# First layer's S5 loads on ScalarE's queue: input weights behind the constants, the others behind the first exponential

### What does this kernel compute?

```python
lam = lax.complex(lam_re, lam_im)
dt = jnp.exp(log_dt)[:, None]
lam_bar = jnp.exp(lam * dt)
b_mat = lax.complex(b_re, b_im)                       # 32 groups x 64 states x 16 channels
b_bar = ((lam_bar - 1.0) / lam)[:, :, None] * b_mat
c_mat = lax.complex(c_re, c_im)                       # 32 groups x 16 channels x 64 states
...
bu = jnp.einsum('gph,blgh->blgp', b_bar, u_c)
a_cum, s = lax.associative_scan(_linear_recurrence_op, (a_elems, bu), axis=1)
states = s + a_cum * h[:, None]
y = jnp.einsum('ghp,blgp->blgh', c_mat, states).real
```

### What was edited?

The two loads of `s5_b` and the three of `s5_lam` and `log_dt` are issued right behind the constants, ahead of ScalarE's first exponential (that of the silu of `c`). The four loads of `s5_c`, `s5_d` and `s5_b_glu` are issued behind that exponential, ahead of `mod_b`, `x` and the layer norm's columns. `s5_b` has a semaphore of its own, and `v_s5_in` waits for it alone; `v_s5_cx` waits for the other four. In the second layer the six loads stay where they were. ScalarE's step for the six loads leaves its order string.

```diff
--- before.py
+++ after.py
@@ -399,7 +399,7 @@
     ("attention1", "a"): "dckbcdkdbcbkccddbcdbdccbbddcbbcdcbdbcbdcdckkdkkbckk",
     ("attention1", "pe"): "dcdcbkccbcbccdddbdbbccbbddccbbddddbddbdccccccdccccbbbbbddcbccdddddcdccckbkkccbkkkkkk",
     ("attention1", "v"): "kbccddddbbcbccdckddkbcdbcdbccddccbdbdcdcbcdbcccdbdddddcbcddcdbcbckkk",
-    ("start", "a"): "prrrrrrrpprrprrprrppppppppppppppppppppppp",
+    ("start", "a"): "prrrrrrpprrprrprrppppppppppppppppppppppp",
     ("start", "pe"): "rpppppprpprrprrrrpprrrprppprrrrppppppppppppppppppp",
     ("start", "v"): "rprrrrrrrrrrrrrrpppprrppprrpppprpprppppppppppppppppppp",
     ("out0", "a"): "xxrrwwrxxrrwwwrrwxrrxxwwwwwwwwxxxwxxxx",
@@ -1114,7 +1114,7 @@
         Y2, W1 = COF.rearrange("p (q n) -> p q n", q=4), SIF.rearrange("p (q n) -> p q n", q=4)
         s5_pe, s5_v, s5_a = signal("s5_pe"), signal("s5_v"), signal("s5_a")
         sw_pe, sw_v, sw_a = signal("s5_weights_pe"), signal("s5_weights_v"), signal("s5_weights_a")
-        s5_lam_in, s5_bc_in = signal("s5_lam_in", by=16), signal("s5_bc_in", by=16)
+        s5_lam_in, s5_b_in, s5_c_in = signal("s5_lam_in", by=16), signal("s5_b_in", by=16), signal("s5_c_in", by=16)
         P32 = HALF[1][0:32, :]
         LDT = P32[:, 31 * 128:31 * 128 + 2]
         (P_TH, P_R, P_CR, P_CI, P_A1, P_B1, P_A2, P_B2, P_A3, P_B3, P_A4, P_B4) = range(12)
@@ -1234,16 +1234,22 @@
         def job(x):
             return "job" + "".join(map(str, x))
 
-        def a_s5_in(a, l):
-            if l:
-                a.wait_ge(s5_pe, 0, "u1")
+        def a_s5_b_in(a, l):
             for dst, src in ((XBS[l][0][:, 0], w["s5_b_re"][l].rearrange("(j g) p h -> (g p) j h", g=2)),
-                             (XBS[l][0][:, 1], w["s5_b_im"][l].rearrange("(j g) p h -> (g p) j h", g=2)),
-                             (CNS[l][:, 0], w["s5_c_re"][l].rearrange("(k g) h p -> (g h) k p", k=4)),
+                             (XBS[l][0][:, 1], w["s5_b_im"][l].rearrange("(j g) p h -> (g p) j h", g=2))):
+                a.dma(dst, src).then_inc(s5_b_in)
+
+        def a_s5_c_in(a, l):
+            for dst, src in ((CNS[l][:, 0], w["s5_c_re"][l].rearrange("(k g) h p -> (g h) k p", k=4)),
                              (CNS[l][:, 1], w["s5_c_im"][l].rearrange("(k g) h p -> (g h) k p", k=4)),
                              (sm(352 + 8 * l, 4), w["s5_d"][l, :].rearrange("(q p) -> p q", p=128)),
                              (sm(356 + 8 * l, 4), w["s5_b_glu"][l, :].rearrange("(q p) -> p q", p=128))):
-                a.dma(dst, src).then_inc(s5_bc_in)
+                a.dma(dst, src).then_inc(s5_c_in)
+
+        def a_s5_in(a, l):
+            a.wait_ge(s5_pe, 0, "u1")
+            a_s5_b_in(a, l)
+            a_s5_c_in(a, l)
 
         def pe_s5_jobs(pe, l, banks, jobs):
             for x in jobs:
@@ -1303,7 +1309,7 @@
         def v_s5_in(v, l):
 
             yield
-            v.wait_ge(s5_bc_in, 6 * (l + 1))
+            v.wait_ge(s5_b_in, 2 * (l + 1))
             if l:
                 for j in range(4):
                     v.wait_ge(s5_pe, 0, f"v{j}")
@@ -1325,6 +1331,7 @@
                 yield
 
         def v_s5_cx(v, l):
+            v.wait_ge(s5_c_in, 4 * (l + 1))
             for z in range(2):
                 x = v.tt(CX[:, z], CNS[l][:, z].unsqueeze(2).broadcast_to([128, 4, 2, 64]),
                          KC[:, K_GM:K_GM + 2].unsqueeze(1).unsqueeze(3).broadcast_to([128, 4, 2, 64]), MUL)
@@ -3426,8 +3433,6 @@
 
         def a_s5_first(a):
             yield from a_s5_rows(a)
-            yield
-            a_s5_in(a, 0)
             yield from a_s5_jobs(a, 0, S5_BANKS[0], JOBS)
 
         def pe_program(pe):
@@ -3516,9 +3521,11 @@
 
         def a_program(a):
             a.dma(KC[:, :], w["consts"]).then_inc(consts_in)
+            a_s5_rows_in(a)
+            a_s5_b_in(a, 0)
             a.wait_ge(silu_v, 0, "clamped")
             a.act(sm(16, 8), sm(16, 8), ACT.Exp, scale=-1.0).then_inc(silu_a)
-            a_s5_rows_in(a)
+            a_s5_c_in(a, 0)
             a.dma(CB[0:96, 128:256], w["mod_b"].rearrange("l (j p) -> (l j) p", p=128)).then_inc(first_in)
             a.dma(X, w["x"].rearrange("o (t p) n -> p (o t) n", p=128)).then_inc(first_in)
             for at, n, src in ((0, 16, w["ln_mix_g"]), (16, 16, w["ln_mix_b"]), (32, 16, w["ln_ffn_g"]), (48, 16, w["ln_ffn_b"])):
```

### What did one profiled run look like?

How to read it: one execution, slowest core, us unless ns; L and a number is a source line. 1 busy time by engine, 2 the same in 40 slices (tenths; PEclk the granted TensorE clock), 3 DMA queues, 4 the chain that set the end, 5 groups by cost and what they waited for, 6 DMA issues and landing times.

```text
span 2775.7 us, 32431 instructions
## 1 busy us (share of the span) xinstructions
PE 2515.6 (91%) x12361; PEld 2011.3 (72%) x12361; DVE 2080.8 (75%) x2252; ACT 1461.2 (53%) x1533; POOL 18.1 (1%) x29
## 2 busy tenths in 40 slices
PE   6988688989685999999999999998888999978998
PEld 2736577777355888888888888876677887868787
DVE  6687787665875899989998998997866554875554
ACT  1221433444133787777777777774544444544543
POOL 0001000000000000000000000000000000000000
PEclk8997899999797999999999999999999999988999
DMA  7551247753141999999999999995313553503452
GB/s 243 179 163 61 93 178 253 250 200 123 47 152 61 353 351 357 356 355 356 355 360 371 374 349 354 366 342 195 105 34 105 181 185 107 188 1 107 137 182 91
DMA packets 274342, 598.12 MB, mean 215 GB/s; under 512 B 28721, under 2 KB 37247, under 8 KB 273025
## 3 DMA queue, kind: packets, MB, share of 16 engines
q1 hardware_dynamic: 252144, 580.30, 59.0%
q10 hardware_dynamic: 22034, 15.67, 2.1%
HBM read 594.87 MB, written 1.06 MB: 215 GB/s over the span
## 4 chain that ended last, share of the span: by engine, by line
PE 64%; DVE 26%; ACT 4%; issue 2%; ACTq 1%; DMA 1%; DVEq 0%; POOLq 0%
PE PS L215 62%; DVE WL L171 7%; DVE MW L171 2%; PE PS L237 2%; DVE WF L171 2%; DVE AR L171 2%; ACT WH L207 2%; ACTq L150 1%; DVE MOD L171 1%; DVE H L171 1%; DVE SMALL L182 1%; DVE HF L171 1%; DVE AR L179 1%; ACT AR L207 1%; DVE X L171 1%
## 5 line engine op out<-in xcount | busy, mean ns | idle before, releaser
L171 DVE TENSOR_TENSOR WL<-RG,WH 128x1024 fp32r<-128x1024 f32 (+1 forms) x558 | 919.4, 1648 | 370.6 <-ACT WH L207 338.2
L207 ACT ACTIVATE WH<-RG 128x1024 fp32r<-128x1024 f32 (+1 forms) x558 | 781.7, 1401 | 614.4 <-PE PS L215 559.3
L215 PE MATMUL PS<-WH,HTR 128*128 128x512 f32 (+2 forms) x2856 | 835.5, 391 | 40.2 <-DVE HTR L171 14.4
L215 PEld LDWEIGHTS PS<-WH,HTR 128*128 128x128 f32 x2856 | 539.6, 190 | 153.2 <-DVE HTR L171 15.7
L215 PE MATMUL PS<-WL,HTR 128*128 128x512 f32 (+2 forms) x1428 | 498.3, 388 | 1.1 <-DVE WL L171 1.1
L215 PE MATMUL PS<-WH,ATR 128*128 128x512 f32 x1624 | 454.6, 392 | 17.1 <-DVE WL L171 9.1
L215 PEld LDWEIGHTS PS<-WH,ATR 128*128 128x128 f32 x1624 | 303.9, 188 | 81.5 <-DVE WL L171 15.7
L215 PE MATMUL PS<-MW,HTR 128*128 128x512 f32 x1332 | 330.0, 395 | 1.2 <-DVE MW L171 0.8
L215 PEld LDWEIGHTS PS<-WL,HTR 128*128 128x128 f32 x1428 | 272.0, 191 | 55.6 <-DVE WL L171 2.4
L215 PEld LDWEIGHTS PS<-MW,HTR 128*128 128x128 f32 x1332 | 244.5, 188 | 55.5 <-DVE MW L171 7.0
L171 DVE TENSOR_TENSOR MW<-RG,MW 128x2048 fp32r<-128x2048 f32 x112 | 256.8, 2293 | 12.0 <-ACT MW L207 0.4
(11 more groups left out here) (230 smaller groups left out, 2002.2 us busy)
## 6 DMA issues: line engine op xcount, KB each, us to landing
RG<-in_moe_w_gate SPq DMA_DIRECT2D x112, 1024.0 KB, 6.7
RG<-in_moe_w_up SPq DMA_DIRECT2D x112, 1024.0 KB, 6.5
RG<-in_moe_w_down SPq DMA_DIRECT2D x112, 1024.0 KB, 6.5
RG<-in_w_ff SPq DMA_DIRECT2D x64, 1024.0 KB, 5.2
RG<-in_mod_w SPq DMA_DIRECT2D x48, 1024.0 KB, 5.3
RG<-in_w_in SPq DMA_DIRECT2D x34, 1024.0 KB, 5.6
RG<-in_w_out SPq DMA_DIRECT2D x16, 1024.0 KB, 5.1
RG<-in_ffn_w_gate SPq DMA_DIRECT2D x14, 1024.0 KB, 5.1
```

The lines of the kernel that those rows point to most:

```text
L171: return self.did(lambda: self.e.tensor_tensor(o, a, b, op))
L207: return self.did(lambda: self.e.activation(o, a, f, bias=bias, scale=scale))
L215: return self.did(lambda: self.e.matmul(o, l, r, start=start, stop=stop))
```

### What were the times without the change?

| | |
|---|---|
| time, median of 3 runs | 2778.54 us (2777.42 to 2783.44) |
| the profiled execution | 2777.45 us, span 2775.7 us |
| TensorE, VectorE, ScalarE busy | 91%, 75%, 53% of the span |
| the chain that ended last, by engine | PE 64%, DVE 26%, ACT 4%, issue 2%, ACTq 1%, DMA 1% |
| VectorE busy from 20 to 45 us | 11.22 of 25 us |
| TensorE busy from 20 to 45 us | 20.79 of 25 us |

### Faster or slower?

New time over old: 1.0027, so close to no change.

The changed kernel takes 2784.82 us (median of 20 runs, 2780.22 to 2795.94) against 2779.13 us before (20 runs, 2770.85 to 2786.59). The ratio is 1.0027, with a 95% interval of 1.0018 to 1.0037: slower by 5 to 10 us. The profiled execution took 2783.06 us, its span is 2781.3 us.

The account below looks back on a forecast made before the run. It took VectorE as the bound until 64 us: `s5_c_re`'s issue held to 25.5 us, the exponential near 33 us, rows to 53 us, input weights some 8 us late. From 2778.5 us it predicted 2786.5 us, range 2767 to 2796 us.

Parts of the forecast that it names:

- the time until which ScalarE's queue is held: ScalarE's queue at the kernel's start: the issue of `s5_c_re`, behind the `s5_b` loads, was to end near 25.5 us.
- A saving can't exceed the wait of 11.56 us, and the row arithmetic stays: VectorE before the input weights: at most its 11.56 us idle for S5 loads can go; 20.3 us of row arithmetic stay.
- The issues block ScalarE until `s5_b_re` has landed: ScalarE's early issues: constants land at 6.5 us, `s5_b_re` some 17 us later, near 23.5 us; held issue ends near 25.5 us.
- If ScalarE is held until `s5_b_im` has landed as well, the loss is nearer 15 us: Worse case for ScalarE's early issues: held until the second `s5_b` load lands too, for a loss nearer 15 us.
- The issue of `s5_c_re` is the one that is held: ScalarE's queue behind the `s5_b` loads: the issue of `s5_c_re` is held, ending near 25.5 us.
- The other issues behind it take 7.5 us (4.3 us for the last S5 loads, 3.2 us for six more): ScalarE behind `s5_c_re`: last S5 issue 4.3 us later, then six issues of 0.53 us each before the exponential.
- The exponential near 33 us, `PC` near 53 us, the input weights 8 us late: Exponential of `log_dt` near 33 us, 19 us late; rows end near 53 us; input weights start some 8 us late.

### Why was the prediction right?

The forecast was slower, 2786.5 us, 8 us above the time before that it started from; 2784.82 us was measured, 5.7 us above. The mechanism was the forecast one, and one term of its sum was mis-sized: the time until which ScalarE's queue is held (25.5 us forecast, 20.97 us measured).

**The main cause.** The two early `s5_b` loads, each of 2048 pieces of 64 bytes, make the issues on the same queue wait, and the program has put ScalarE's exponential of `log_dt` behind these issues. That exponential opens 20 us of VectorE arithmetic on rows; the result is copied into `PC`, and only then can VectorE start on the input weights, which multiply `s5_b` by it. With the change ScalarE's queue was held 6.82 us for the second of the two and 8.85 us for the load behind it, and the exponential came at 28.47 us (31.74 us in a second trace) instead of 13.50 us. The rows moved along. What the change removes, VectorE's wait of 11.56 us for the loads, is smaller than that delay: 14.97 + 0.15 - 11.46 = 3.66 us lost at the start of the input weights in the first trace, 7.1 us in the second against a second one of before. With the two `s5_b` loads issued by SyncE (from 8.96 us), the other loads back in their old places and the exponential back at 13.61 us, the input weights started at 33.92 us instead of 45.56 us and the kernel took 2772.55 us against 2778.39 us.

**Point by point.**

- *A saving can't exceed the wait of 11.56 us, and the row arithmetic stays.* Right. The rows took 20.65 us from the exponential to the end of `PC` (28.47 to 49.12 us), 20.5 us before. With the `s5_b` loads issued by SyncE the whole wait was gained: 11.64 us at that point, of which 0.18 us came from an earlier `PC`. Of this 5.84 us showed in the time.
- *The issues block ScalarE until `s5_b_re` has landed.* Right for this place, and mis-sized. The forecast put the landing 17 us behind that of the constants, at 23.5 us, and the end of the blocked issue at 25.5 us. It landed 17.4 us behind its own issue, beside the constants, at 20.6 us, and the issue ended at 20.97 us. The sum was 4.5 us too late there, 2.9 us for the landing and 1.6 us for what follows it (2.0 us forecast, 0.4 us measured). That the landing itself releases the queue isn't shown: the second layer's loads of the same shape held the queue too, and there the held issue ended between 0.4 us before and 0.1 us after the landing.
- *If ScalarE is held until `s5_b_im` has landed as well, the loss is nearer 15 us.* It wasn't: `s5_b_im` landed at 24.9 us, and the four loads of `s5_c`, `s5_d` and `s5_b_glu` had all been issued by 23.33 us.
- *The issue of `s5_c_re` is the one that is held.* It was, but the wait isn't its own. With the C group (the loads of `s5_c`, `s5_d` and `s5_b_glu`) moved back behind the sines, the next load in the queue, `mod_b`, was held the same 8.85 us, and the exponential was still late, at 24.02 us. The kernel then took 2782.93 us against 2778.57 us, not the 2770 us that was expected if the C group's own issues were what blocked.
- *The other issues behind it take 7.5 us (4.3 us for the last S5 loads, 3.2 us for six more).* 7.50 us in one trace, 11.19 us in the other. The first match is luck: it was 2.4 and 5.1 us. This term isn't constant: these issues wait too, some of them 1.2 to 2.4 us apiece where 0.5 us was reckoned.
- *The exponential near 33 us, `PC` near 53 us, the input weights 8 us late.* 28.47 and 31.74 us, 49.12 and 52.4 us, 3.7 and 6.9 us late against the first trace of before. The forecast was later than both because it had the held issue end too late.
- *The late exponential of the silu*, ScalarE's first, wasn't in the forecast. It moved TensorE's first matmul from 9.44 to 13.22 us and cost nothing that shows: after its first 40 matmuls TensorE idled 14.63 us for the rows. Put back in front of the loads, it gave TensorE its early start (9.79 us) and a slower kernel, 2799.50 us, since the loads then held the exponential of `log_dt` until 38.77 us.
- *The gain of waiting for `s5_b` alone* shows in the stage and not clearly in the time: with only the semaphore split, and every load issued where it was before, the input weights started at 40.73 us, 4.83 us earlier, and the kernel took 2775.80 us, ratio 0.9990 (0.9979 to 1.0001).

**On the page that bears on it.** The Trainium skill, in "DMA: Bandwidth & Descriptors", section "Issuing engines are not separate DMA queues", says that transfers started from several engines run on the same 16 DMA engines, and that using several only saves the sequencer's time of initiating, "which is usually small relative to the DMA itself". The traces fit the first half as far as they go: `s5_b_re` took 18.4 us to land from SyncE and 17.4 us from ScalarE. They differ on the second here: issuing `s5_b_im` and the load behind it held ScalarE for 6.82 + 8.85 = 15.67 us, against 21.7 us from the first issue to the landing of both, and it is this initiating time that decided the outcome.

**What stays open.** With `s5_b` early and the C group late the stage is level with before in its trace, yet the timed ratio is 1.0016 (1.0004 to 1.0028). With `s5_b` on SyncE the stage is 12 us shorter in its trace, yet the timed gain is 3 to 8 us. The profiled execution of the latter took 2768.35 us, near the fastest of its 11 runs (2767.93 to 2776.68 us), so one trace doesn't stand for all. How the stage went in the untraced runs isn't known. Taken together, the four runs with a part of the change, or with the loads placed otherwise, measured 2.4 to 6.4 us more than the shift of a mark in their traces (ScalarE's issue of a later load of `mod_b`, near 364 us) against the mean of the two of before would give (1.1 us later with the C group late gave 4.4 us, 12.2 us earlier with SyncE's issues gave 5.8 us). So a cost further behind, common to these runs, isn't ruled out; for the change itself the two agree (5.7 us), partly by luck, as its two traces differ by 6.1 us at the mark. That the many pieces are what holds the queue is argued, not shown: two loads of the same 128 KB in 512 pieces held the two issues behind the first for only 0.53 us each, but no run cut `s5_b` into fewer pieces. Nor was it settled why the nine issues behind `s5_c_re` took 12.9 us in the run with the silu exponential first.

### What carries over to other kernels?

Ahead of moving a load earlier, look at how long its issue, and above all the next issue on that queue, holds the engine, and at what that engine computes behind it; a load of thousands of small pieces is early only on a queue whose engine has nothing urgent to do. An issue that is held where its engine is idle delays only the loads; moved ahead of a computation, it delays that as well. A wait that a change removes is worth only what is left after the chain behind it has been rescheduled: here 11.56 us removed against 15 us added in the first trace.

### What was not expected of the hardware?

- On ScalarE the wait isn't in the issue of the load of many pieces itself but in the next two issues. `s5_b_re`'s own issue took 0.39 to 0.51 us in all seven traces that have it there; the issue behind it 6.0 to 6.8 us; the one behind that 8.8 to 13.1 us, and it ended 0.3 to 2.2 us after `s5_b_re` had landed, whether it loaded `s5_c_re` or `mod_b`. On SyncE, behind five loads of 1 MB, `s5_b_re`'s own issue took 4.47 us, and the issue behind it ended 3.3 us before `s5_b_re` landed.
- Its price isn't fixed. The second layer's loads of the same shape, issued at 155 us in the first trace of the changed kernel, landed in 4.8 and 5.3 us (17.4 and 21.2 us in the first layer), and the two issues behind the first took 1.98 and 1.93 us (ScalarE's timeline):

```profile
155.41 0.39 ACTq L150 DMA_DIRECT2D AR<-in_s_b_re  x1
155.83 1.98 ACTq L150 DMA_DIRECT2D AR<-in_s_b_im  x1
157.84 1.93 ACTq L150 DMA_DIRECT2D CB<-in_s_c_re  x1
```

The core's DMA engines moved 200 GB/s then (155 to 162 us) and 347 GB/s around the first layer's (3 to 21 us). That this traffic sets the price is likely and wasn't tested.
